# S5 products read their operands in place, and GpSimd's order of power tables, rotation tables and convolutions is another

### Which function is being tuned?

```python
def s5_mixer(u, ...):                       # first mixer of four, on 512 of the projected columns
    dt = exp(log_dt); a_bar = exp(lam * dt)             # lam complex, 32 groups x 64 states
    b_bar = ((a_bar - 1.0) / lam)[..., None] * b
    bu = complex(einsum('blgh,gph->blgp', uf, real(b_bar)), einsum('blgh,gph->blgp', uf, imag(b_bar)))
    states = associative_scan(s_t = a_bar * s_{t-1} + bu_t)
    y = einsum(real(states), c_re) - einsum(imag(states), c_im) + d * uf
    y = gelu(y); z = y @ glu_w + glu_b; val, gate = split(z)
    return val * sigmoid(gate)

def first_block(x, meta_tokens, ...):
    h = concatenate([meta, x])                          # 16 + 256 tokens, width 2048
    proj = rmsnorm(h, g_pre_mix) @ w_in                 # 4620 columns
    y_ssm  = s5_mixer(s_u, ...)
    y_ml   = mlstm_mixer(...)     # first: silu(causal_dwconv(concat(q, k), conv_w)), 4 taps
    y_fx   = fox_mixer(...)       # attention with forget gates
    y_pool = pool_mixer(...)      # (window means of 2, 4, 8, 16 tokens - u) @ pool_w
    h = h + rmsnorm(concatenate([y_ssm, y_ml, y_fx, y_pool]) @ w_out, g_post_mix)
    ff = square(relu(rmsnorm(h, g_pre_ffn) @ mlp_w1)) @ mlp_w2
    return (h + rmsnorm(ff, g_post_ffn))[:, 16:]

def reference(...):
    return second_block(first_block(...), ...)   # two layers: latent attention + retention, MLP 2048-8192-2048
```

### What does the change do?

- `b_u` and `c_s` read `Bt`, `pT` and `Ct` directly; `blocks(a)`, its three copies and the semaphore `cur` are gone. `b_u` waits for the evacuated U tile instead (`evA`).
- `powers()` starts as soon as `prm_c` is there; the wait for all transposes of x (`tr`) comes after it, ahead of the first rotation table, which is written over x.
- Three small loads of gate biases go from POOL's queue to SyncE's.
- `rotations(0)` to `(5)` follow each other with only their own waits (`yst`); `rotations(6)` comes after two convolutions and `rotations(7)` after five, and each convolution waits for its own tile only.
- `pool_w` is loaded at the start of the program, and not after the last S5 product.

```diff
--- before.py
+++ after.py
@@ -267,7 +267,6 @@
 
         flat_x = x[:, :, :].rearrange("p r n -> p (r n)")
         rot = [[carve(flat_x, 2 * L * (2 * i + c), 2, L) for c in range(2)] for i in range(2)]
-        u_cur = carve(flat_x, 8 * L, L)
         rt1 = carve(flat_x, 9 * L, 2, L)
         v1M = carve(flat_x, 11 * L, HEADS1, DH + 1)
         vfM = carve(flat_x, 11 * L + 516, HEADS1, DH)
@@ -313,8 +312,6 @@
 
 
         flat_up = up_lo[:, :, :].rearrange("p a n -> p (a n)")
-        b_cur = carve(flat_up, 0, 2, P)
-        c_cur = carve(flat_up, 2 * P, 2, 4, 32)
         pool_w = carve(flat_up, 0, 4, P)
         pos_i = sb("pos_i", [P, RT], I32)
 
...
@@ -412,6 +409,11 @@
                 for (c0, at, width), loaded in zip(GATES, ("raw", "rawg", "rawh")):
                     sp.dma_start(tile[:, :, at:at + width], w[512 * u:512 * u + 512, c0:c0 + width].rearrange(
                         "(k p) n -> p k n", p=P)).then_inc(sig[f"{loaded}{u}"], 16)
+            sp.wait_ge(sig["tr"], STAGES["first_norm"]["tr"])
+            with nc.allow_non_contiguous_dma(reason="vectors"):
+                gb = A["ml_gate_bias"].rearrange("o n -> n o")
+                for i, src in enumerate((gb[0:HEADS1], gb[HEADS1:2 * HEADS1], A["fx_gate_bias"].rearrange("o n -> n o"))):
+                    sp.dma_start(gbias[0:HEADS1, i:i + 1], src).then_inc(sig["ld_gb"], 16)
             for q in range(2, LAST + 1):
                 group(q)
 
@@ -696,23 +698,23 @@
                 a, half = divmod(s, 2)
                 if half == 0:
 
-                    pe.wait_ge(sig["cur"], a + 1)
+                    pe.wait_ge(sig["evA"], a + 1)
 
                 pe.wait_ge(sig["yev"], s + 2)
                 for jj in range(2):
                     q = slice(64 * half + 32 * jj, 64 * half + 32 * jj + 32)
                     for c in range(2):
-                        last = mm(psum(2 + 2 * jj + c, L), b_cur[q, c, :], u_cur[q, :], start=True, stop=True)
+                        last = mm(psum(2 + 2 * jj + c, L), Bt[q, c, a, :], pT[q, T_U + a, :], start=True, stop=True)
                 last.then_inc(sig["bu"], 1)
 
             def c_s(s):
 
                 pe.wait_ge(sig["yst"], s + 1)
                 for jj in range(2):
-                    j = 2 * (s % 2) + jj
-                    q = slice(32 * j, 32 * j + 32)
-                    mm(ps[q, 2, 0:SEQ], c_cur[:, 0, j, :], bur[:, jj, 0:SEQ], start=True, stop=False)
-                    last = mm(ps[q, 2, 0:SEQ], c_cur[:, 1, j, :], bui[:, jj, 0:SEQ], start=False, stop=True)
+                    j = 2 * s + jj
+                    q = slice(32 * (j % 4), 32 * (j % 4) + 32)
+                    mm(ps[q, 2, 0:SEQ], Ct[:, 0, j, :], bur[:, jj, 0:SEQ], start=True, stop=False)
+                    last = mm(ps[q, 2, 0:SEQ], Ct[:, 1, j, :], bui[:, jj, 0:SEQ], start=False, stop=True)
                 last.then_inc(sig["yps"], 1)
 
             def values_in(t, bank):
@@ -2390,6 +2392,7 @@
                 pool.memset(Ct, 0.0).then_inc(sig["zeros"], 1)
 
                 pool.dma_start(cst[:, first:n_const], A["constants"][:, first:n_const]).then_inc(sig["ld_cst2"], 16)
+                pool.dma_start(pool_w, A["pool_w"].rearrange("o g c d -> c (o g) d")).then_inc(sig["ld_pw"], 16)
 
 
                 def doubled(table_c, table_s, at):
@@ -2439,15 +2442,6 @@
                     pool.drain()
                     tt(rot_s, rot_s, t, ADD).then_inc(sig["s5rot"], 1)
                     pool.drain()
-
-                def blocks(a):
-
-                    if a:
-
-                        pool.wait_ge(sig["yps"], 2 * a)
-                    pool.tensor_copy(u_cur, pT[:, T_U + a, :])
-                    pool.tensor_copy(b_cur, Bt[:, :, a, :])
-                    pool.tensor_copy(c_cur, Ct[:, :, 4 * a:4 * a + 4, :]).then_inc(sig["cur"], 1)
 
                 def convolve(m):
 
@@ -2482,36 +2476,21 @@
                     return tt(u[:, tok], mean, u[:, tok], SUB)
 
                 pool.wait_ge(sig["prm_c"], 1)
+                powers()
+
                 pool.wait_ge(sig["tr"], STAGES["first_norm"]["tr"])
-                gb = A["ml_gate_bias"].rearrange("o n -> n o")
-                for i, src in enumerate((gb[0:HEADS1], gb[HEADS1:2 * HEADS1], A["fx_gate_bias"].rearrange("o n -> n o"))):
-                    pool.dma_start(gbias[0:HEADS1, i:i + 1], src).then_inc(sig["ld_gb"], 16)
-                powers()
-                rotations(0)
-
-                pool.wait_ge(sig["yev"], 2)
-                pool.wait_ge(sig["evA"], 4)
-                blocks(0)
-                rotations(1)
-                rotations(2)
-                blocks(1)
-                rotations(3)
-                rotations(4)
-                blocks(2)
-                rotations(5)
-
-                pool.wait_ge(sig["evA"], tiles_before(6))
-                for m in range(4):
-                    convolve(m)
-                rotations(6)
-
-                pool.wait_ge(sig["evA"], tiles_before(7))
-                convolve(4)
-                convolve(5)
-                blocks(3)
-                rotations(7)
-                convolve(6)
-                convolve(7).then_inc(sig["cv1"], 1)
+                for s in range(6):
+                    rotations(s)
+
+                for m in range(8):
+                    if m == 2:
+                        rotations(6)
+                    if m == 5:
+                        rotations(7)
+
+                    pool.wait_ge(sig["evA"], tiles_before(5) + m + 1)
+                    last = convolve(m)
+                last.then_inc(sig["cv1"], 1)
 
                 pool.wait_ge(sig["evA"], tiles_before(8))
                 for g in range(4):
@@ -2522,9 +2501,6 @@
                 pool.wait_ge(sig["fxs"], 1)
                 tt(stage[:, :, SEQ:2 * SEQ], pT[:, T_FQ:T_FQ + 4, tok], stage[:, :, 0:SEQ].bitcast(F32), SUB).then_inc(sig["fxl"], 1)
 
-                pool.wait_ge(sig["yps"], ST // 2)
-                pool.dma_start(pool_w, A["pool_w"].rearrange("o g c d -> c (o g) d")).then_inc(sig["ld_pw"], 16)
-
                 def first_panels(name, n=1):
 
                     Q = st.stage(name)["quad"]
@@ -2541,7 +2517,7 @@
                     pool.dma_start(gain, src.rearrange("o n -> (o n)").partition_broadcast(P)).then_inc(sig["ld_gain"], 16)
 
 
-                pool.wait_ge(sig["cur"], UT)
+                pool.wait_ge(sig["yps"], ST // 2)
                 gains(A["g_post_mix"])
 
                 pool.wait_ge(sig["mxl"], 1)
```

More of the change, by code:

```diff
@@ L328, in build @@
                  "tT", "tr", "trhi", "upd", "uph", "vev", "vtr", "vv", "wm", "wr", "xn", "xp",
-                 "xt", "gsq", "grc", "ret", "msum", "mla", "half", "rsr", "tile", "sq", "ssum", "yps", "yst", "yt", "cur", "prm_c", "s5rot", "yev", "ld_x1", "ld_cst2", "evG", "ld_rows2", "zeros", "cpy2", "rawh0", "rawh1", "rawh2", "rawh3", "xmn", "mo0", "resid0", "zb", "zs"]
+                 "xt", "gsq", "grc", "ret", "msum", "mla", "half", "rsr", "tile", "sq", "ssum", "yps", "yst", "yt", "prm_c", "s5rot", "yev", "ld_x1", "ld_cst2", "evG", "ld_rows2", "zeros", "cpy2", "rawh0", "rawh1", "rawh2", "rawh3", "xmn", "mo0", "resid0", "zb", "zs"]
         sig = {n: ctx.enter_context(nc.semaphore(n)) for n in names}
```

### Where does the old version spend its time?

How to read it: one execution, slowest core, us unless ns; L and a number is a source line. 1 busy time by engine, 2 the same in 40 slices (tenths; PEclk the granted TensorE clock), 3 DMA queues, 4 the chain that set the end, 5 groups by cost and what they waited for, 6 DMA issues and landing times.

```text
span 3435.7 us, 45536 instructions
## 1 busy us (share of the span) xinstructions
PE 3322.6 (97%) x17167; PEld 2819.8 (82%) x17167; DVE 1869.7 (54%) x1844; ACT 1460.6 (43%) x1627; POOL 405.4 (12%) x352
## 2 busy tenths in 40 slices
PE   6999999999999899999999999999999999999998
PEld 5988788888888788778888888878877888888886
DVE  5887565555444544555555544454455555554444
ACT  4334454334344433454443344444445443343443
POOL 5376010000000100630000000000063000000000
PEclk9999999999999999999999999999999999999999
DMA  6444556655555455425666555545542566655553
GB/s 172 148 126 132 187 172 188 191 183 188 192 194 195 147 191 178 140 100 182 185 186 191 185 194 195 192 166 194 184 140 93 191 186 191 184 189 191 194 195 134
DMA packets 204733, 598.48 MB, mean 174 GB/s; under 512 B 16209, under 2 KB 57393, under 8 KB 166721
## 3 DMA queue, kind: packets, MB, share of 16 engines
q1 hardware_dynamic: 203216, 589.58, 52.9%
q0 software_dynamic: 1408, 7.41, 0.6%
HBM read 594.86 MB, written 2.10 MB: 174 GB/s over the span
## 4 chain that ended last, share of the span: by engine, by line
PE 86%; DVE 4%; issue 3%; POOLq 3%; ACT 2%; POOL 1%; DVEq 1%; DMA 0%; ACTq 0%; SPq 0%
PE ps L493 47%; PE ps L558 20%; PE ps L562 10%; PE ps L908 3%; DVE wlo L1695 2%; ACT whi L1132 1%; PE ps L1059 0%; PE ps L523 0%; POOLq L2461 0%; PE ps L1058 0%; POOLq L2463 0%; POOLq L2441 0%; DMA x<-in_x 0%; POOLq L2435 0%; POOLq L2437 0%
## 5 line engine op out<-in xcount | busy, mean ns | idle before, releaser
L1695 DVE TENSOR_TENSOR wlo<-raw,whi 128x2048 fp32r<-128x2048 f32 (+2 forms) x547 | 1258.9, 2302 | 1305.4 <-ACT whi L1132 1305.2
L1132 ACT CAST whi<-raw 128x2048 fp32r<-128x2048 f32 (+2 forms) x552 | 1034.7, 1874 | 1546.8 <-PE ps L493 975.7
L558 PE MATMUL ps<-xT,whi 128*128 128x512 f32 x3072 | 839.2, 395 | 0.1
L493 PE MATMUL ps<-whi,stage 128*128 128x512 f32 x3168 | 785.6, 390 | 3.0 <-DVE wlo L1695 2.4
L493 PEld LDWEIGHTS ps<-whi,stage 128*128 128x128 f32 x3168 | 594.2, 188 | 127.6 <-DVE wlo L1695 4.0
L558 PEld LDWEIGHTS ps<-xT,whi 128*128 128x128 f32 x3072 | 525.4, 189 | 70.6 <-issue 0.3
L562 PEld LDWEIGHTS ps<-xT,wlo 128*128 128x128 f32 x3072 | 471.6, 189 | 64.9
L562 PE MATMUL ps<-xT,wlo 128*128 128x256 f32 x3072 | 489.2, 281 | 0.0
L493 PE MATMUL ps<-whi,xT 128*128 128x512 f32 x1856 | 466.9, 388 | 11.0 <-DVE wlo L1695 6.5
L493 PE MATMUL ps<-wlo,stage 128*128 128x512 f32 x1584 | 424.3, 389 | 0.0
L493 PEld LDWEIGHTS ps<-whi,xT 128*128 128x128 f32 x1856 | 344.8, 189 | 87.7 <-DVE wlo L1695 10.8
(11 more groups left out here) (421 smaller groups left out, 2142.6 us busy)
## 6 DMA issues: line engine op xcount, KB each, us to landing
raw<-in_mlp_w SPq DMA_DIRECT2D x128, 1024.0 KB, 5.1
raw<-in_w_up SPq DMA_DIRECT2D x128, 1024.0 KB, 5.3
raw<-in_w_down SPq DMA_DIRECT2D x128, 1024.0 KB, 4.9
raw<-in_w_in SPq DMA_DIRECT2D x100, 1024.0 KB, 5.2
raw<-in_w_o SPq DMA_DIRECT2D x32, 1024.0 KB, 5.0
raw<-in_w_out SPq DMA_DIRECT2D x16, 1024.0 KB, 5.2
raw<-in_w_in SPq DMA_DIRECT2D x16, 832.0 KB, 4.5
raw<-in_w_uq SPq DMA_DIRECT2D x8, 768.0 KB, 4.2
```

Source lines behind the costliest of these rows:

```text
L493: last = mm(psum(bank, width), x_of(part, r), w[:, s, at + c0:at + c0 + width], start=start and part == 0 and w is whi, stop=stop and part ...
L558: mm(psum(bank + j), whi[:, u % 2, c:c + P], xT[:, k, :], start=k == 0, stop=False)
L1132: act.copy(whi[:, u % 2, 0:width], raw[:, u, 0:width]).then_inc(sig["hi"], 1)
L1695: tt(wlo[:, u % 2, 0:width], raw[:, u, 0:width], whi[:, u % 2, 0:width].bitcast(F32), SUB).then_inc(sig["lo"], 1)
```

### What were the times without the change?

| | |
|---|---|
| time, median of 3 runs | 3436.47 us (3435.35 to 3436.77) |
| profiled execution, its own time | 3437.53 us |
| its span | 3435.7 us |
| PE busy | 3322.6 us, 97% |
| DVE / ACT / POOL busy | 1869.7 / 1460.6 / 405.4 us |
| mean granted TensorE clock | 0.988 |

### Did it help?

The kernel needs nearly the same time, 0.45% less.

The changed kernel took 3420.93 us (median of 5 runs, 3420.7 to 3422.22), the kernel before 3436.47 us (5 runs, 3435.35 to 3437.21): 15.5 us less, a ratio of 0.9955 with a 95% interval of 0.9944 to 0.9967. The profiled execution took 3420.93 us, its span is 3418.9 us, its mean granted clock 0.990. The difference of the two spans, 16.8 us, is 1.3 us more than that of the medians.

What follows compares the result with a forecast made beforehand. PE, 97% busy, was taken to bound the kernel, so only its waits in the first 330 us could move. The sum was 3436.5 - 8.7 - 5.4 = 3422.4 us, range 3418.5 to 3428.

Steps and rivals of the forecast that it cites:

- First wait: PE, done with gate panels at 66.9 us, waits for POOL's copy before B u of step 0; removal gives 8.7 us.
- The step that failed: From its turn, DVE works without a gap to group 3's first panel, so PE gets the whole 8.7 us shift.
- Second wait: PE waits 4.1 us at B u of step 6, then runs at half clock; DVE's turn comes 5.4 us earlier.
- The other copies lay off the path: POOL's copies other than the two PE waited for were given no term in the sum.
- a margin of 12 us: POOL's work behind the second rotation moves some 7 us, PE 14; its 12 us before the mixer product should hold.
- The half clock "hidden behind DVE": After the wait at B u of step 0, PE's half clock is hidden behind DVE; no separate gain counted.
- The way to the slow side: Through the projection, POOL stretches DVE's panels and reaches the pooled tiles over 20 us late: 3444 us; chance of slower 0.03.

### Why the prediction came true, and which of its terms did not

**The main cause.** PE stood twice for GpSimd's copies of the S5 operands, 9.5 us and 4.1 us, and ran at a granted clock of 0.50 behind each wait; the change takes both waits away, and has the rotation tables ready early enough, and out of DVE's way, for that to count. Each half by itself does little: the kernel before with the products reading in place, and all else as it was, took 3429.62 us against 3436.3 (6.7 us less); the changed kernel with the copies put back, and `pool_w` loaded late again, took 3433.38 us (2.9 less); the whole change gives 15.5 us. Where the other 5.9 us are was seen in the traces of these kernels: with in-place operands but late tables PE waited 6.3 us for a panel that DVE could not begin, so the first wait hardly paid; with the early tables, but the copies kept, the second wait grew from 4.1 to 8.65 us; and with in-place operands and the old order of the convolutions PE lost 3.1 us by the first tile of group 7.

**The forecast** of 3422.4 us (3418.5 to 3428), faster with 0.91, met 3420.93 us. Its sum of 14.1 us is close to the 15.5 measured, but in part by luck, as errors in its terms cancel: the first wait gave 3.3 us less than its term and the second 1.1 us more, 0.5 us net were lost in between, and 4.0 us (2.5 ahead of the second wait, 1.5 behind it) came where the sum had no term.

- *First wait, put at 8.7 us.* That not PE but the first table and DVE would set the stretch was right: with the power tables started late again (38.8 instead of 35.9 us) the time rose by 3.4 us. DVE began to turn back at 70.33 us, near the forecast 69.9, 8.4 us earlier than before (0.9 us of that was there ahead of the first wait). The step that failed is that DVE's chain would keep this lead in full and PE get all of it. GpSimd began its second table at once, and beside it DVE's next panel took 3.19 us instead of 2.28, so that PE began this panel 7.6 us earlier than before (79.29 us against 86.91). PE had stood 3.9 us for it and ran at a granted clock of 0.50 behind that wait until about 82 us, with no later wait for DVE until 102.5 us to hide it in: at the next finished tile the lead was 6.3 us, 5.4 without the 0.9. With the second table held back the panel took 2.28 us again and the two sums ahead of it 0.73 and 0.72 us instead of 1.29 and 1.88, PE's wait was 1.2 us with the clock at 1.00 behind it, and PE was 3.8 us further ahead. That kernel was slower all the same, at 3423.9 us (13.3 us less than the kernel before, which took 3437.18 beside it), since the table then lay beside the next operations of DVE.
- *Second wait, put at 5.4 us.* Measured 6.5 us between the two traces, 6.0 us with the in-place operands alone. DVE began to turn back the product 5.2 us earlier against the rest, as forecast (the wait of 4.1 us and 1.0 us of the product, which takes 1.19 us at full clock), but was then also faster, since GpSimd's table 7 no longer lay beside it: the two sums that took 1.48 and 1.88 us took 0.73 and 1.29 us.
- *"The other copies lay off the path"*: the traces show no wait of PE for any other.
- *The order of the convolutions* had no term in the sum, only a margin of 12 us for GpSimd's chain that had to hold. It held (13.6 us between the last window mean and the pooled product before, 5.9 us now), but the order is worth 5.0 us of the 15.5: with the old order put back the changed kernel took 3425.93 us. GpSimd's table for step 6 then ran while DVE turned back step 5, the panel behind it took 3.44 us, and PE waited 2.0 us, with the half clock behind it; and two waits of 0.5 and 0.6 us later in the projection, which the changed kernel hasn't, were there again. Moving only that table ahead took this loss away at its place, and brought the same one (a wait of 2.02 us) one step later with table 7; that kernel took 3428.9 us. So the traces show what the convolutions in between are of use for: they keep a table and DVE's panel apart. That kernel's time alone, 3.0 us above the one it was made from, doesn't show it.
- *The half clock "hidden behind DVE"* was true of the wait that the change takes away, not of shorter ones in the changed kernel. In the kernel before PE ran at 0.50 until about 83.5 us and still came to its next panel just as DVE ended it:

```profile
84.57 2.28 DVE L1695 TENSOR_TENSOR wlo<-raw,whi 128x2048 fp32r<-128x2048 f32 x1
...
86.91 0.39 PE L629 MATMUL ps<-xT,whi 128*128 128x272 f32 x1
```

  In the changed kernel the half clock behind the wait of 3.9 us cost 1.3 us (the lead fell from 7.6 to 6.3 us). And PE ran at 0.50 from 103 to 106 us, behind gaps of 0.1 and 1.0 us around a B u product; the kernel before has gaps of 0.4 and 1.0 us there, at 106 to 109 us, and passed them at 1.00. Between the tiles of groups 2 and 3 the lead fell by 1.1 us. The change need not be the cause of that: the kernel with only table 6 moved ahead, in which everything up to there is as in the changed kernel, had the same wait of 1.0 us at 103.3 us and stayed at 1.00. The changed kernel, and then this one:

```profile
103.00:106.00 3.00, 3.00 (x15) 3.00 (x15) 2.92 (x6) 0.00 (x0) 0.00 (x0) 0.50 0.79 236
...
103.00:106.00 3.00, 2.71 (x21) 2.72 (x22) 2.92 (x6) 0.30 (x1) 0.00 (x0) 1.00 0.55 146
```

**The way to the slow side** was that GpSimd's work would stretch DVE's panels and its own chain come over 20 us late. Panels were stretched (to 3.19 us at the worst), but the chain wasn't late: the window means were done at 307.9 us, and PE's pooled product follows the last tile of group 9 without a wait.

Which of DVE's operations stretch can be told from their inputs. The changed kernel's turning back reads PSUM and x and stays at 0.72 us with GpSimd at work beside it, while operations with both inputs in SBUF stretch; two lines of its DVE timeline show the pair:

```profile
72.24 0.71 DVE L1968 TENSOR_TENSOR big<-ps,x 128x544 f32<-128x544 f32 x1
...
74.23 1.88 DVE L1971 TENSOR_TENSOR big<-big 128x544 f32<-128x544 f32 x1
```

The Trainium skill, "SBUF — State Buffer", section "Who interferes with whom", says that a DVE instruction with two SBUF inputs contends with a GpSimd instruction that reads SBUF, and one with at most one SBUF input, outside the two-port modes, does not. These lines agree, 0.71 against 1.88 us for the same shape. The Trainium skill, "SBUF — State Buffer", section "SBUF: two separate sides", says that whichever of the two starts first has the shared port pair for its whole instruction and the other fully blocks. The trace agrees both ways. GpSimd's last operation on the first table (66.99 us) began 0.2 us behind DVE's panel (66.78 us), which stayed at 2.29 us; GpSimd's took 3.31 us, 1.33 us where it ran free in the kernel before, and ended 1.2 us behind the panel. Ten us later GpSimd was first (75.68 to 77.08 us): DVE's panel, begun at 76.04 us, took 3.19 us and ended 2.15 us behind that operation.

What stays open is what decides whether a short gap halves the clock. And the 5.9 us that come only with both halves rest on medians, each with an interval some 7 us wide, and on the waits seen in the traces.

### To carry to other kernels

When you remove a wait, look for what ends second: here the first copy hid a table that was ready only 1.3 us before it, and a DVE that would have to work before PE could. Plan a helper engine's long operations by what the others do at that time and not only by when it is free; with the old order of GpSimd's last two tables and its convolutions put back, 5.0 of the 15.5 us were gone. And test the parts of a change together as well as alone, since here they gave 9.6 us singly and 15.5 together.

### What did the runs show of the hardware?

- DVE's 128x2048 subtraction of two SBUF tensors took 2.26 to 2.29 us alone, and also where GpSimd's operation began after it. Where one of GpSimd's had begun first, it took longer by nearly what that one had still to run: 0.91 us longer with 1.04 us left (3.19 us), 1.16 with 1.29 left (3.44 us), 2.19 with 2.32 left (4.47 us). So long operations of GpSimd cost it most: it took 2.3 to 2.9 us beside the convolutions (269 to 272 elements an operation), 2.3 to 3.45 us beside the tables (544 elements), and 4.47 us behind an operation of 1024. Its products with one input in PSUM stayed at 0.70 to 0.73 us beside either.
- The granted clock behind waits isn't a function of the wait just ahead alone. In `w_out` PE waits 4.18 us for DVE in both kernels; the 5 us around its end had a mean clock of 0.77 before and 0.55 after, and the lead fell by 0.9 us (16.3 to 15.4 us). Stretches of the kernel before and of the changed one (us, PE, PEld, DVE, ACT, POOL busy, clock, DMA):

```profile
395.00:400.00 5.00, 3.01 (x9) 2.38 (x10) 3.52 (x2) 2.39 (x2) 0.71 (x1) 0.77 0.64 190
...
378.70:383.70 5.00, 2.97 (x7) 2.42 (x8) 3.52 (x2) 2.42 (x2) 0.72 (x1) 0.55 0.62 193
```
